# Six and four modulation rows turned to columns by way of DRAM, in place of products on TensorE

## The chip, the cores and the metric

The kernel runs on one core of one Trainium2 chip. The metric is the device time of one execution in microseconds, as the median of a few runs. The engines are TensorE (PE in the profile, PEld its weight loads), VectorE (DVE), ScalarE (ACT), GpSimd (POOL) and SyncE (SP). DMAs are issued here by SyncE, ScalarE and GpSimd, each from its own queue, in the order of its program.

## The reference, cut to what matters

The reference is one step of a two-layer network over 384 tokens (128 context tokens and 256 latent ones) of 1024 features. Each layer is modulated: six vectors of 1024 numbers per conditioning (one for context tokens, one for latent ones) shift, scale and gate the tokens.

```
m = (silu(cond) @ mod_w[l] + mod_b[l]).reshape(2, 6, 1024)   # rows 0..5
h  = rms_norm(x, norm1_g[l]) * (1 + m[:, 1]) + m[:, 0]
x  = x + m[:, 2] * mixer(h)             # layer 1: attention and RWKV-7; layer 2: gated DeltaNet and attention
h2 = rms_norm(x, norm2_g[l]) * (1 + m[:, 4]) + m[:, 3]
x  = x + m[:, 5] * moe(h2)              # 64 experts, 6 of them per token, and a shared one
```

"Rows" below are these six vectors. `mod_w` is 24 MB for each layer: 24 pieces of 1 MB, each of which is multiplied with the two conditionings.

## The kernel before, in words

The program gives each engine its own order of instructions, written out by hand in one block per engine; semaphores alone tie them together. Tokens stand in columns: `xT` holds features on 128 partitions (8 features each) by 384 tokens. So the modulation is wanted as columns too: `mods[p, row, j, c]`, feature 8p + j of row and conditioning c.

**How a row is made.** SyncE loads the pieces of all weights, in one fixed order (`weight_pieces`), through a ring of six slots; a load waits until the products that used its slot have released it (`ring_released`). For a row s of layer l, `mod_rows_part` (L657) multiplies four pieces, each with two halves of 512 features and two parts of the sum, into four strips of 32 partitions of one PSUM bank: of each strip, two partitions hold the two conditionings. At the fourth piece the engine drains and signals `mod_rows_ready`. ScalarE copies the bank to SBUF (`save_rows` L1417, `save_next_rows` L1413). Then `turn_mods` (L674) makes columns of it: for each of 8 j and two halves a product with the saved rows as weights and a two-column selector as moving data, which also adds the two parts of the sum. These 16 products leave 128 x 16 numbers in PSUM.

**Where that stands.** Rows 0 and 1 of layer 1 come first. Rows 2 to 5 of layer 1 are spread over the six blocks of layer 1's input projection (`projection`, L700), since their weights come through the same ring: after a block the pieces of `MOD_PIECES` follow, and a row that is complete is turned after the next block, into bank 7. After the last block stand the last turn, two neighbour steps (`near`) for the token shift, and a barrier of TensorE, ScalarE and VectorE (`phase_end`). Before the barrier VectorE adds the bias to rows 2 to 5 (`add_bias`, L1838) from bank 7 into `mods`. They are first read at layer 1's output projection.

The six rows of layer 2 are spread over the six units of RWKV (`rwkv`, L906), which is a chain of small products: a unit is one tile of 128 tokens in one direction, and its work inverts triangular blocks in five levels of products and joins, with copies by ScalarE and additions by VectorE in between. Row u is multiplied during unit u (`unit_mods`) into bank 1, and turned in the next unit, between the products of level 2 and the decay sums (`decay_sums`, L880), into bank 0; ScalarE copies the result to `next_mods` (`save_next_mods` L1423). The sixth is turned in the last unit, after the products of level 1. At the hand-over from unit u to u + 1 ScalarE copies the next rows out of bank 1, TensorE turns four token matrices through banks 0 to 3 (`turn_unit`, L892), and ScalarE copies two of the results (L1608, L1609) and then the solutions of the unit (L1652), for which TensorE waits.

Layer 2 begins with a barrier and `add_bias(1, 0, 6)`, which reads `next_mods`.

Attention of layer 1 (`attend`) follows its projection: ScalarE first issues ten DMAs (cached keys and values, RWKV's parameters, two outputs), then copies the turned queries; 24 scores follow, each with a maximum by VectorE, an exponential by ScalarE and a turn and a product by TensorE.

## Time and profile before

| What | us |
| --- | --- |
| median of three runs | 2525.47 |
| their range | 2519.80 to 2529.96 |
| the profiled execution, from its first to its last instruction (span) | 2522.8 |
| TensorE busy in it | 2063.3 (82%) |
| VectorE busy | 795.7 (32%) |
| ScalarE busy | 373.1 (15%) |

The page gives the profiled execution's time as its span; what may lie around it is not shown there. The mean granted clock of TensorE is 0.911 of its full speed. Modulation and layer 1's projection end at some 213 us, its attention at 268, RWKV at 598; the routed experts of layer 1 take from some 720 to 1330, after which layer 2 goes the same way with its own mixer. The experts' weights come at about 400 GB/s.

In the rows below, a row of a timeline gives start, duration, engine, line of the kernel, operation, what is written from what, the shape and the number of instructions merged, and in brackets the idle time before it with what ended that. One product of 32-bit numbers is two instructions in the trace, so that 16 products read x32. Line 648 is the one line in the kernel that issues most products, and 1810, 1818, 1824 and 1377 are such helpers too; what a row is must be told by its tiles and shapes. In the rows, `ring,cond` is a row's product, `consts,arena` or `consts,params` of 128x2 with 128*64 weights is a turn of rows.

### The profile page before, as it was taken

How to read it: one execution, taken by the hardware profiler on the slowest of the kernel's cores; microseconds unless marked ns; L12 is line 12 of the kernel's file. 1: busy time of each engine (PE TensorE's matmuls, PEld its weight loads, DVE VectorE, ACT ScalarE, POOL GpSimd, SP SyncE). 2: the span in 40 equal slices, each digit the busy share in tenths (PEclk: the TensorE clock that was granted, in tenths of full speed). 3: DMA queues.
4: the chain of work that ended last, by engine and by line, in shares of the span. 5: the costliest groups of instructions: out<-in, count | busy, mean ns of one | idle time of the engine just before them, and what ended most of it. 6: DMA issues, size and time to landing. Idle time of an engine off the chain costs nothing.

```text
span 2522.8 us, 37334 instructions
## 1 busy us (share of the span) xinstructions
PE 2063.3 (82%) x15513; PEld 1416.7 (56%) x15513; DVE 795.7 (32%) x1674; ACT 373.1 (15%) x851; POOL 333.0 (13%) x380
## 2 busy tenths in 40 slices
PE   4997899998788888889836998677878888988882
PEld 2445577778655556556523445666755555655551
DVE  1134345562321111111133465555241111111114
ACT  1002322220111111111100124111011111111110
POOL 0000233440011111111100000232001111111100
PEclk8997889998789999999977999788879999999996
DMA  7542222213249999999980122000036999999994
GB/s 305 215 152 73 84 95 96 69 69 105 92 154 412 390 403 394 407 410 398 397 338 34 67 84 76 1 2 10 8 124 221 415 397 403 401 403 403 385 385 180
DMA packets 122402, 571.21 MB, mean 226 GB/s; under 512 B 26352, under 2 KB 30064, under 8 KB 70768
## 3 DMA queue, kind: packets, MB, share of 16 engines
q1 hardware_dynamic: 85392, 496.07, 50.1%
q0 software_dynamic: 26624, 56.67, 5.9%
q10 hardware_dynamic: 10208, 15.95, 1.8%
q8 instruction: 128, 2.10, 0.3%
q14 instruction: 50, 0.41, 0.0%
HBM read 564.36 MB, written 46.20 MB: 242 GB/s over the span
## 4 chain that ended last, share of the span: by engine, by line
PE 55%; DMA 27%; DVE 10%; issue 3%; ACT 1%; PEld 1%; SPq 1%; ACTq 0%; PEldq 0%; POOL 0%; DVEq 0%; POOLq 0%
PE bank L648 51%; DMA ring<-in_exp_w_up 16%; DMA ring<-in_exp_w_down 7%; DVE arena L1810 5%; DMA mixed<-choice_rows 2%; PEld bank L648 1%; PE bank L1277 1%; DVE mixed L1810 1%; DVE hT L1815 1%; PE bank L793 1%; DVE xT L1818 1%; PE bank L897 1%; DMA rope<-in_rope 1%; SPq L356 1%; DMA ring<-in_exp_w_gate 0%
## 5 line engine op out<-in xcount | busy, mean ns | idle before, releaser
L648 PE MATMUL bank<-ring,arena 128*64 128x256 f32 (+4 forms) x5264 | 890.5, 434 | 148.4 <-DMA ring<-in_exp_w_up 65.7
L648 PEld LDWEIGHTS bank<-ring,arena 128*64 128x64 f32 (+2 forms) x5264 | 539.2, 151 | 445.4 <-issue 351.2
L1824 DVE COPY arena<-bank 128x512 f32<-128x512 f32 (+3 forms) x291 | 153.5, 532 | 828.3 <-PE bank L648 453.4
L648 PE MATMUL bank<-arena 64*64 64x64 f32 (+8 forms) x5972 | 335.4, 242 | 52.5 <-DVE arena L1810 37.1
L648 PEld LDWEIGHTS bank<-arena 64*64 64x64 f32 (+3 forms) x5972 | 300.1, 152 | 110.4 <-issue 80.4
L648 PE MATMUL bank<-ring,hT 128*128 128x512 f32 (+2 forms) x672 | 267.1, 555 | 20.3 <-DVE hT L1815 18.2
L648 PEld LDWEIGHTS bank<-ring,hT 128*128 128x128 f32 x672 | 127.3, 197 | 159.9 <-issue 138.8
L2620 POOL TENSOR_TENSOR arena<-arena,consts 64x256 f32<-64x256 f32 x144 | 113.4, 787 | 763.9 <-DVE arena L1824 388.7
L2634 POOL DMA_INDIRECT choice_rows<-arena x76 | 76.3, 1004 | 695.2 <-DVE arena L1824 695.2
L2628 POOL DMA_INDIRECT arena<-token_rows,arena x76 | 77.8, 1023 | 589.3 <-DVE arena L1814 558.5
L1818 DVE SCALAR_TENSOR_TENSOR arena<-bank,arena 128x256 f32<-128x256 f32 (+2 forms) x90 | 45.0, 500 | 343.1 <-PE bank L648 342.8
L648 PE MATMUL bank<-hT,ring 128*128 128x384 f32 x384 | 130.9, 503 | 1.6 <-DVE hT L1824 1.6
L1750 ACT COPY arena<-bank 128x256 f32<-128x256 f32 x76 | 28.4, 374 | 668.9 <-PE bank L1304 668.9
L648 PEld LDWEIGHTS bank<-hT,ring 128*128 128x128 f32 x384 | 105.2, 276 | 23.8 <-issue 4.6
L1810 DVE TENSOR_TENSOR arena<-arena,bank 128x256 f32<-128x256 f32 (+3 forms) x198 | 81.4, 447 | 117.0 <-PE bank L648 114.7
L1810 DVE TENSOR_TENSOR arena<-arena 128x512 f32<-128x512 f32 (+7 forms) x117 | 91.4, 788 | 42.1 <-DMA arena<-choice_rows 34.8
L648 PE MATMUL bank<-arena,consts 128*128 128x512 f32 (+3 forms) x204 | 80.2, 537 | 28.0 <-ACT arena L1377 13.0
L1277 PE MATMUL bank<-consts,arena 128*128 128x128 f32 x608 | 80.6, 277 | 9.7 <-issue 9.7
L1756 ACT COPY arena<-bank 128x512 f32<-128x512 f32 x76 | 44.5, 585 | 281.9 <-PE bank L648 281.9
L1349 PE MATMUL bank<-consts,arena 128*128 128x128 f32 x48 | 10.7, 420 | 82.3 <-DVEq L2579 82.3
L1277 PEld LDWEIGHTS bank<-consts,arena 128*128 128x128 f32 x608 | 70.9, 144 | 11.5 <-issue 11.3
L648 PE MATMUL bank<-ring,cond 128*32 128x512 f32 x384 | 54.4, 670 | 27.8 <-DMA rope<-in_rope 19.6
(169 smaller groups left out, 1429.2 us busy)
## 6 DMA issues: line engine op xcount, KB each, us to landing
ring<-in_exp_w_gate SPq DMA_DIRECT2D x128, 1024.0 KB, 10.2
ring<-in_exp_w_up SPq DMA_DIRECT2D x128, 1024.0 KB, 11.5
ring<-in_exp_w_down SPq DMA_DIRECT2D x128, 1024.0 KB, 11.8
ring<-in_mod_w SPq DMA_DIRECT2D x48, 1024.0 KB, 6.0
ring<-in_od_w_in SPq DMA_DIRECT2D x14, 1024.0 KB, 8.0
arena<-choice_rows POOLq DMA_DIRECT2D x4, 3072.0 KB, 14.2
ring<-in_ev_w_in SPq DMA_DIRECT2D x10, 1024.0 KB, 10.2
ring<-in_ev_w_out SPq DMA_DIRECT2D x4, 1024.0 KB, 4.8
```

The costliest lines, as they stand in the source:

```text
L356: sp.dma_start(slot(n).rearrange("p (c k) -> p c k", c=c), src[l, bass.ds(expert[r], 1)].rearrange("e (p c) n -> (e p) c n", c=c))\
L648: return nc.tensor.matmul(out, lhsT, rhs, start=start, stop=stop, **kw)
L793: last = nc.tensor.transpose(bank[2 + u % 2][:, k * P:(k + 1) * P], A.p[:, u % DEPTH, k * P:(k + 1) * P], C["ident"])
L1277: last = nc.tensor.transpose(bank[c // 4][:, (c % 4) * P:(c % 4 + 1) * P], g_x[u % 2][:, c * P:(c + 1) * P], C["ident"])
L1750: nc.scalar.copy(g_ht[u % 2], heads(bank[4][:, 0:2 * P], 2)).then_inc(sem("ht_saved"), 1)
L1756: nc.scalar.copy(g_y[u % 2][:, 0:512], bank[5][:, :]).then_inc(sem("slots_saved"), 1)
L1810: return nc.vector.tensor_tensor(out, a, b, op)
L1818: return nc.vector.scalar_tensor_tensor(out=out, in0=a, scalar=s, in1=b, op0=op0, op1=op1)
L1824: return nc.vector.tensor_copy(out, a)
L2620: last = nc.gpsimd.tensor_tensor(inv.off[k % 2][g][p, :, :], inv.nt[g][p, :, p], mask, ALU.mult)
L2628: nc.gpsimd.indirect_dma_start(g_x[u % 2], None, x_rows[l], rows, bounds_check=NTOK - 1, oob_is_err=False).then_inc(sem("gathered", u % 2) ...
L2634: nc.gpsimd.indirect_dma_start(y_rows[l], rows, g_y[u % 2], None, bounds_check=TOP_K * NTOK - 1, oob_is_err=False).then_inc(sem("scattered ...
```

## The change

Two turns stay on TensorE, those of rows 0 and 1 of layer 1. The ten others are gone, with the six copies to `next_mods`. In their place ScalarE, after it has saved a row's strips, waits for that copy and issues two stores into a DRAM tensor, `modulation_rows[layer, row, c, 4, 512]`, one for each conditioning, four partitions of 2 KB each (`store_rows`). Later it waits for these stores and issues one fetch (`fetch_rows`) that reads the row back as columns: 128 partitions by 4 runs of 8 numbers, into a new SBUF tile `mod_raw[p, row, c, part, j]`. VectorE adds the two parts of the sum in a new operation and then the bias as before.

So that the four partitions of a conditioning stand in the order of the sum's part and then the half, the strips of a row's products change from 64 x half + 32 x part to 64 x part + 32 x half, for all rows but the first two.

```
+            def store_rows(l, s, rows):
+                act.wait_ge(sem("mod_rows_saved"), 6 * l + s + 1)
+                for c in range(2):
+                    load(mod_dram[l, s, c], rows[c::32, :], sem("mod_rows_stored"))
+            def fetch_rows(l, s):
+                act.wait_ge(sem("mod_rows_stored"), 32 * (s - 1 if l == 0 else 5 + s))
+                src = mod_dram[l, s].rearrange("c (i h) n -> (c i) (h n)", i=2).rearrange("q (p j) -> p q j", j=J)
+                load(mod_raw[:, s, :, :, :].rearrange("p c i j -> p (c i) j"), src, sem("mod_raw_loaded"))
...
 # TensorE, mod_rows_part
-                            o = 64 * half + 32 * i
+                            o = 64 * half + 32 * i if (l, s) in ((0, 0), (0, 1)) else 64 * i + 32 * half
 # TensorE, projection: after each block, and after the last
-                        for s in owed:
-                            turn_mods(0, s, 7, 2 * J * s, mod_rows[s % 2]).then_inc(sem("mods_turned"), 1)
 # TensorE, decay_sums and, for the last unit, rwkv
-                if u:
-                    turn_mods(1, u - 1, 0, 2 * J, next_rows)
...
-                        turn_mods(1, u, 0, 2 * J, next_rows)
 # ScalarE, save_rows
-                if s >= 2:
+                if s in (2, 3):
                     act.wait_ge(sem("mods_turned"), s - 1)
+                elif s > 3:
+                    act.wait_ge(sem("mod_rows_stored"), 32 * (s - 3))
 # ScalarE, projection, after a block's copies
+                        if i:
+                            for s in rows_done_after(i - 1):
+                                fetch_rows(0, s)
                         for s in rows_done_after(i):
                             save_rows(s)
+                            store_rows(0, s, mod_rows[s % 2])
 # ScalarE, attend, before the first exponentials
+                    for s in rows_done_after(len(EVEN_BLOCKS) - 1):
+                        fetch_rows(0, s)
 # ScalarE, rwkv: before the units, after level 2 of the last unit, and at each hand-over
+                store_rows(1, 0, next_rows)
...
-                        act.wait_ge(sem("gate_ready"), 1)
-                        save_next_mods(u)
+                        fetch_rows(1, u)
...
-                        save_next_mods(u)
+                        fetch_rows(1, u)
                         save_next_rows(u + 1).then_inc(sem("mod_rows_saved"), 1)
                         save_turned(u + 1)
+                        store_rows(1, u + 1, next_rows)
 # VectorE, add_bias: columns from mod_raw but for rows 0 and 1 of layer 1
+                    link(nc.vector.tensor_tensor(mods[:, a:b, :, :].rearrange("p s j c -> p s c j"),
+                                                 mod_raw[:, a:b, :, 0, :], mod_raw[:, a:b, :, 1, :], ALU.add))
 # VectorE, start of layer 2
+                    dve.wait_ge(sem("mod_raw_loaded"), 16 * 10)
 # VectorE, end of the projection, and attend after the maximum of score 10
-                    dve.wait_ge(sem("mods_turned"), 6)
-                    add_bias(0, 2, 6)
...
+                    if A.even and u == 10:
+                        dve.wait_ge(sem("mod_raw_loaded"), 16 * 4)
+                        add_bias(0, 2, 6)
```

The rest of the diff moves no instruction: short helpers (`mm`, `tt`, `stt`, `copy`, `f`) are replaced by the calls that they wrapped, so that lines are told apart, and the semaphores of layer 2's mixer are replaced by those of RWKV's with the counts carried on. SyncE's and GpSimd's orders stay as they were.

TensorE, in an RWKV unit after the first, from the products of levels 1 and 2 to the joins of level 2 (`arena 64x64`); `ring,cond` is a piece of the next row, `64x2` is a turn of rows, `params,consts` and `128x2` are the decay sums. Before:

```order
L648 MATMUL bank<-ring,cond 32x512 x4
L648 MATMUL bank<-arena 64x64 x48
L648 MATMUL bank<-consts,params 64x2 x16
L648 MATMUL bank<-params,consts 128x512 x2
L648 MATMUL bank<-consts,params 128x2 x4
```

and now:

```order
L666 MATMUL bank<-ring,cond 32x512 x4
L816 MATMUL bank<-arena 64x64 x48
L876 MATMUL bank<-params,consts 128x512
L877 MATMUL bank<-params,consts 128x512
L879 MATMUL bank<-consts,params 128x2 x4
```

The 16 products of the turn are gone; the decay sums follow the products of level 2 directly.

ScalarE, at the hand-over from one RWKV unit to the next: the level's copies, the next rows from bank 1 (`params<-bank`), the two turned matrices (`ring<-bank`), the solutions (64x4x64). Before:

```order
L1580 COPY arena<-bank 128x256 x4
L1424 COPY next_mods<-bank 128x16
L1415 COPY params<-bank 128x512
L1608 COPY ring<-bank 128x4x128
L1609 COPY ring<-bank 128x4x128
L1652 COPY arena<-bank 64x4x64 x4
```

and now:

```order
L1582 COPY arena<-bank 128x256 x4
L1375 DMA mod_raw<-modulation_rows 128x4x8
L1401 COPY params<-bank 128x512
L1610 COPY ring<-bank 128x4x128
L1611 COPY ring<-bank 128x4x128
L1375 DMA modulation_rows<-params 4x512 x2
L1655 COPY arena<-bank 64x4x64 x4
```

The small copy has become the issue of the last row's fetch, and the issues of two stores stand between the turned matrices and the solutions.

VectorE, from the last neighbour step of the projection into the attention loop; `128x1` are the maxima of scores. Before:

```order
L1810 TENSOR_TENSOR arena<-arena 128x256
L1810 TENSOR_TENSOR mods<-bank,mod_b 128x64
L1818 SCALAR_TENSOR_TENSOR mods<-mods,gains 128x16
L1824 COPY arena<-bank 128x128 x3
L1821 TENSOR_REDUCE arena<-bank 128x1 x6
```

and now, first at the end of the projection and then in the loop:

```order
L1923 TENSOR_TENSOR arena<-arena 128x256
L2044 COPY arena<-bank 128x128 x3
L1818 TENSOR_REDUCE arena<-bank 128x1 x6
...
L1818 TENSOR_REDUCE arena<-bank 128x1 x5
L1838 TENSOR_TENSOR mods<-mod_raw 128x4x2x8
L1840 TENSOR_TENSOR mods<-mods,mod_b 128x64
L1845 SCALAR_TENSOR_TENSOR mods<-mods,gains 128x16
```

The bias has moved behind the eleventh maximum, with one more operation ahead of it.

## Rows read from the trace of the kernel before

**Rows 1.** The page: span, and the chain that ended last by engine.

```profile
span 2522.8 us, 37334 instructions
...
PE 55%; DMA 27%; DVE 10%; issue 3%; ACT 1%; PEld 1%; SPq 1%; ACTq 0%; PEldq 0%; POOL 0%; DVEq 0%; POOLq 0%
```

**Rows 2.** Groups by shape on PE, 90 to 215 us: count, busy us, mean ns.

```profile
L648 PE MATMUL bank<-ring,cond 128*32 128x512 f32 x104 | 13.4, 631 | 1.7 <-ACT arena L1421 1.5
L648 PE MATMUL bank<-consts,arena 128*64 128x2 f32 x128 | 8.3, 260 | 1.1 <-ACT arena L1421 0.8
```

**Rows 3.** Windows: length; busy PE, PEld, DVE, ACT, POOL; PEclk, DMA share, GB/s.

```profile
100.00:150.00 50.00, 49.50 (x191) 23.10 (x193) 19.24 (x27) 3.57 (x10) 0.00 (x0) 1.00 0.38 140
```

**Rows 4.** Timeline of PE in layer 1's projection: turns and their successors.

```profile
117.30 2.09 PE L648 MATMUL bank<-consts,arena 128*64 128x2 f32 x32
119.32 1.92 PE L648 MATMUL bank<-ring,cond 128*32 128x512 f32 x16
...
199.61 2.78 PE L648 MATMUL bank<-ring,cond 128*32 128x512 f32 x24
203.14 2.09 PE L648 MATMUL bank<-consts,arena 128*64 128x2 f32 x32 [0.75 <-ACT arena L1421]
205.16 1.99 PE L648 MATMUL bank<-arena,consts 128*128 128x256 f32 x8
```

**Rows 5.** Timeline of DVE at the end of that projection.

```profile
211.74 0.43 DVE L1810 TENSOR_TENSOR arena<-arena 128x256 f32<-128x256 f32 x1
...
212.56 0.18 DVE L1818 SCALAR_TENSOR_TENSOR mods<-mods,gains 128x16 f32<-128x16 f32 x1
```

**Rows 6.** Timeline of PE in the second RWKV unit.

```profile
358.14 2.09 PE L648 MATMUL bank<-consts,params 128*64 128x2 f32 x32
360.16 2.60 PE L648 MATMUL bank<-params,consts 128*128 128x512 f32 x4
```

**Rows 7.** Windows from a turn's end to the level's next wait, four units.

```profile
360.16:368.82 8.66, 8.39 (x95) 6.89 (x93) 1.66 (x5) 0.63 (x2) 0.47 (x2) 0.61 0.00 0
410.17:420.00 9.83, 9.57 (x94) 7.38 (x93) 1.65 (x5) 0.61 (x2) 0.72 (x2) 0.53 0.00 1
460.98:468.09 7.11, 6.85 (x95) 4.83 (x93) 2.55 (x6) 0.57 (x2) 1.53 (x3) 0.80 0.01 2
509.20:514.93 5.73, 5.46 (x95) 4.28 (x93) 1.65 (x5) 0.62 (x2) 0.46 (x2) 1.00 0.02 4
```

**Rows 8.** Timeline of ACT at the first hand-over between units.

```profile
327.91 0.84 ACT L1580 COPY arena<-bank 128x256 f32<-128x256 f32 x2 [4.60 <-PE bank L648]
...
328.71 0.61 ACT L1415 COPY params<-bank 128x512 f32<-128x512 f32 x1
331.44 0.58 ACT L1608 COPY ring<-bank 128x512 f32<-128x512 f32 x1 [2.12 <-PE bank L897]
...
332.39 0.64 ACT L1652 COPY arena<-bank 64x256 f32<-64x256 f32 x2
```

**Rows 9.** Timeline of PE at the same hand-over.

```profile
329.46 1.07 PE L897 MATMUL bank<-consts,params 128*128 128x128 f32 x8
...
332.82 1.14 PE L648 MATMUL bank<-arena 64*64 64x64 f32 x16 [0.35 <-ACT arena L1652]
```

**Rows 10.** DMA issues on ACT's queue: start, time of the issue itself.

```profile
41.46 0.39 ACTq L1389 DMA_DIRECT2D params<-in_a_qn  x1
41.88 0.61 ACTq L1389 DMA_DIRECT2D params<-in_a_kn  x1
...
43.53 2.93 ACTq L1389 DMA_DIRECT2D params<-in_b_ka  x1
...
217.93 1.45 ACTq L1389 DMA_DIRECT2D out_v_a<-arena  x1
```

**Rows 11.** Timeline of DVE in layer 1's attention: maxima of scores 12 and 13.

```profile
236.50 1.02 DVE L1821 TENSOR_REDUCE arena<-bank 128x1 f32<-128x384 f32 x2 [1.69 <-PE bank L648]
```

**Rows 12.** DMA issues by line: tile, count, KB, median us to landing.

```profile
params<-in_a_qn ACTq DMA_DIRECT2D x1, 256.0 KB, 17.1
```

More of the change, by code:

```diff
@@ L645, in _ @@
             used = [0]
-            def mm(out, lhsT, rhs, start=True, stop=True, **kw):
-                return nc.tensor.matmul(out, lhsT, rhs, start=start, stop=stop, **kw)
             def end_phase():
@@ L678, in turn_mods @@
                     for half in range(2):
-                        last = mm(bank[b][64 * half:64 * (half + 1), o + 2 * j:o + 2 * j + 2], buf[:, j::J], strips[half])
+                        last = nc.tensor.matmul(bank[b][64 * half:64 * (half + 1), o + 2 * j:o + 2 * j + 2], buf[:, j::J], strips[half], start=True, stop=True)
                 return last
@@ L697, in norm @@
                 for c in range(J):
-                    last = mm(bank[1][:, 0:NTOK], C["ones"], squares[:, c, :], c == 0, c == J - 1)
+                    last = nc.tensor.matmul(bank[1][:, 0:NTOK], C["ones"], squares[:, c, :], c == 0, c == J - 1)
                 last.then_inc(sem("sumsq_ready"), 1)
@@ L823, in blocks @@
                     p = block_rows(b)
-                    last = mm(out[p, h, :], lhsT[p, h, :], rhs[p, h, :])
+                    last = nc.tensor.matmul(out[p, h, :], lhsT[p, h, :], rhs[p, h, :], start=True, stop=True)
                 return last
@@ L832, in turn_blocks @@
                             p = block_rows(b)
-                            last = mm(inv.out[g]["turned"][p, h, :], inv.off[0][g][p, h, :], C["ident"][p, p])
+                            last = nc.tensor.matmul(inv.out[g]["turned"][p, h, :], inv.off[0][g][p, h, :], C["ident"][p, p], start=True, stop=True)
                     last.then_inc(inv.sem("turned", g), 1)
@@ L977, in rwkv @@
                         for j in range(4):
-                            last = mm(bank[4 + g][first, 64 * j:64 * j + 64], inv.tt[g][first, j, :],
-                                      r_rs[first, 2 * j + g, :])
+                            last = nc.tensor.matmul(bank[4 + g][first, 64 * j:64 * j + 64], inv.tt[g][first, j, :],
+                                      r_rs[first, 2 * j + g, :], start=True, stop=True)
                         last.then_inc(sem("u_ready"), 1)
@@ L983, in rwkv @@
                         for j in range(4):
-                            last = mm(bank[6 + g][second, 64 * j:64 * j + 64], nr[g][first, j, 0, second],
-                                      r_us[first, 2 * j + g, :])
+                            last = nc.tensor.matmul(bank[6 + g][second, 64 * j:64 * j + 64], nr[g][first, j, 0, second],
+                                      r_us[first, 2 * j + g, :], start=True, stop=True)
                         last.then_inc(sem("cross_ready"), 1)
@@ L991, in rwkv @@
                         for j in range(4):
-                            last = mm(bank[4 + g][second, 64 * j:64 * j + 64], inv.tt[g][second, j, :],
-                                      r_rs[second, 2 * j + g, :])
+                            last = nc.tensor.matmul(bank[4 + g][second, 64 * j:64 * j + 64], inv.tt[g][second, j, :],
+                                      r_rs[second, 2 * j + g, :], start=True, stop=True)
                         last.then_inc(sem("u_ready"), 1)
@@ L1034, in delta @@
                             o = ((i * TILES + t) * 2 + d) * 4
-                            last = mm(bank[6][:, o:o + 4], C[m], d_g[:, t, d, :])
+                            last = nc.tensor.matmul(bank[6][:, o:o + 4], C[m], d_g[:, t, d, :], start=True, stop=True)
                 last.then_inc(sem("gsum_ready"), 1)
@@ L1112, in output_projection @@
                     for c in range(J):
[L1113 removed]
+                        last = nc.tensor.matmul(bank[j][:, 0:NTOK], rows(n + c // 2, 2, D)[:, c % 2, j::J], hT[:, c, :], c == 0,
                                   c == J - 1)
@@ L1140, in product @@
                     for c in chunks:
-                        last = mm(bank[b][:, 0:NTOK], w_[:, c, half::2], hT[:, c, :], c == 0, c == J - 1)
+                        last = nc.tensor.matmul(bank[b][:, 0:NTOK], w_[:, c, half::2], hT[:, c, :], c == 0, c == J - 1)
                     return last
@@ L1213, in picks @@
                         part = half_rows(u, j)
-                        last = mm(bank[7][part, o:o + 3], g_one[u % 2][:, t, part], g_tab[:, t, r, :], t == 0,
+                        last = nc.tensor.matmul(bank[7][part, o:o + 3], g_one[u % 2][:, t, part], g_tab[:, t, r, :], t == 0,
                                   t == TILES - 1)
@@ L1235, in result @@
                     for c in range(J):
-                        last = mm(bank[6 + k % 2][:, 0:NTOK], w_[:, c, half::2], hT[:, c, :], c == 0, c == J - 1)
+                        last = nc.tensor.matmul(bank[6 + k % 2][:, 0:NTOK], w_[:, c, half::2], hT[:, c, :], c == 0, c == J - 1)
                     last.then_inc(sem("gu_ready"), 1)
@@ L1316, in output @@
                                 part = half_rows(u, j)
-                                last = mm(bank[5 + half][part, :], g_ht[u % 2][:, c, part],
+                                last = nc.tensor.matmul(bank[5 + half][part, :], g_ht[u % 2][:, c, part],
                                           rows(loops[l] + PIECE_AT["down", u, j], 2, D)[:, c, 512 * half:512 * (half + 1)],
@@ L2263, in rwkv @@
                         src = heads(bank[6 + g][:, 0:256], 4)
-                        last = copy(y, src) if first_visit else tt(y, y, src, ALU.add)
+                        last = nc.vector.tensor_copy(y, src) if first_visit else nc.vector.tensor_tensor(y, y, src, ALU.add)
                     if u in RWKV_KEEPS:
@@ L2499, in one_hot @@
                 place = g_pos[:, :, UNITS[u][0]:UNITS[u][0] + n].unsqueeze(3).broadcast_to([P, TILES, n, slots])
-                tt(out, where, place, ALU.is_equal).then_inc(sem("one_hot_ready"), 1)
+                nc.vector.tensor_tensor(out, where, place, ALU.is_equal).then_inc(sem("one_hot_ready"), 1)
             def index(l, u):
```

500 lines of the change are left out of this document (244 added, 256 removed).

## The prediction

> **What bounds the kernel now.** I read the page's chain first, then the stretches in which the change sits. The chain ends on TensorE for 55% of a span of 2522.8 us [rows 1]; the expert stages, where it ends on weight loads, hold nothing that the change touches. The reader should look for two stretches. In layer 1's projection TensorE works 49.50 of 50 us at the full granted clock while the DMA engines are 0.38 busy [rows 3]: TensorE itself is the limit, not the weights. In RWKV the work of one unit follows the last through TensorE, and the turns of the modulation rows stand between two pieces of it with no idle time noted before or after [rows 6]. So a piece of TensorE work taken out of either stretch should come off the end, unless something behind it is late.
>
> **What goes from TensorE.** Ten turns go, each 16 products of two columns, which the trace shows as 32 instructions. In the projection 128 of them, four turns, stand in one group [rows 2]. A turn costs 119.32 - 117.30 = 2.02 us from its start to the next piece's [rows 4]. Three of the four are such; the last also waits for ScalarE's copy of the rows: the part before it ends at 199.61 + 2.78 = 202.39 and the neighbour products start at 205.16, 2.77 us later [rows 4]. Sum 3 x 2.02 + 2.77 = 8.83 us. The neighbour products need nothing from the turned rows. The cover on which this rests is that the next block's weights are there in time; with the DMA engines 0.38 busy I count no new wait.
>
> The six turns of layer 2's rows in RWKV are each 360.16 - 358.14 = 2.02 us [rows 6], 12.12 in all. What comes next in five of them, the decay sums, needs the sigmoid that ScalarE computes; no idle time is noted before 360.16 or 358.14, and by the code the sigmoid's input is ready a whole level earlier, so I let the sums move up by the full 2.02. In the sixth the gate products move up.
>
> **What goes from VectorE.** The bias of rows 2 to 5 leaves the path to the end of the projection: the last neighbour step ends at 211.74 + 0.43 = 212.17, the bias at 212.56 + 0.18 = 212.74 [rows 5]. That is 0.57 us. It comes back in the attention loop at score 10 as three linked operations, by the same rows some 0.86 us. At scores 12 and 13 VectorE has sat idle for 1.69 us on TensorE [rows 11], so I cost it at 0; without that cover it is 0.86. Layer 2's bias gains one operation of the same kind, about 0.29 us, beside ScalarE's squares of the norm, which do not read it: 0, at most 0.3.
>
> **What is added on ScalarE's queue.** Ten rows, each with two stores and one fetch: 30 DMA issues. In the projection ScalarE waits far more than it works (3.57 of 50 us busy, [rows 3]), and those of rows 2 to 5 end long before the barrier: 0. In RWKV three issues per unit stand where ScalarE is on the path. The fetch comes before the copy of the next rows (328.71 in [rows 8]), on which TensorE's turning of the tokens at 329.46 also waits; that one noted no idle time [rows 9], and the copy ends at 329.32, so 0.14 us are free. The two stores come before the copies at 332.39 [rows 8], and there TensorE does wait for ScalarE, 0.35 us at 332.82 [rows 9].
>
> An issue occupies ScalarE's sequencer, not its arithmetic: the issue at 41.46 lies beside work already handed over. An issue into an empty queue took 0.39 us although it had 1024 pieces (a_qn), the next behind it 0.61 [rows 10]. Nearest to the fetch, alone in its queue with 512 pieces, is the 0.39. It can start once the second copy of 327.91 is handed over, about 328.33, and ends at 328.72, where the copy started before: no loss, some tenths at most. The stores follow that fetch, so I take 0.61 each: from 331.44 to 332.66, against 332.39, a loss of 0.27. I charge 0.3 per unit; five hand-overs give 1.5 us. The ends: 0 with 0.39 for each; with the 1.45 and the 2.93 us that issues took behind many others [rows 10] it is the rival below. Behind the fetch's wait on ScalarE queue the unit's copies, for which TensorE waits; the stores it awaits were issued a unit, some 50 us, earlier, so I count no waiting.
>
> The fetch of row 5 comes at the start of attention, right behind the 1.45 us issue, but beside three copies of the scores' operands: 0, at most 1.5. It must land before score 10, which comes shortly before 236.50 [rows 11], some 14 us after the issue. The nearest transfer, 1024 pieces in a busy queue, took 17.1 us [rows 12]; half the pieces, half of that. If it were late, VectorE would hold all later scores: 2 to 3 us at most by the row.
>
> **The clock.** After the turn, the same stretch of unit work (decay sums and the next joins) took 5.73 us at clock 1.00 in one unit, but 8.66, 9.83 and 7.11 us in three others, at 0.61, 0.53 and 0.80 [rows 7]: TensorE fell from 2.4 to 1.2 GHz in them, after 2 us of products two columns wide. The excess is 2.93 + 4.10 + 1.38 = 8.41 us. Since one unit shows no fall after the same turn, the turn alone does not decide it. Ends: -8.4 if all three go, +8.2 if two units more get a fall like the worst. I take one of three gone, -2.8.
>
> The Trainium skill (TensorE: Matmul & The Clock Gate, Part 1) says that the clock follows how busy TensorE has recently been, with half rate as the default. By it, a stretch without the thin work would keep its clock in all three, and the sum would be -28.4 instead of -22.8 us. The trace agrees that there are two levels, but not that the turn brings the fall each time.
>
> **Sum.** -8.83 - 0.57 - 12.12 + 1.5 - 2.8 = -22.8 us. The profiled span, 2522.8, lies 2.7 below the runs' median of 2525.47, and inside their 2519.80 to 2529.96; I take the difference from the median: 2502.7, say 2503 us. Without the clock's term it is 2505.5.
>
> **Rivals.**
> 1. *ScalarE's issues hold the units* (the other side). If each issue lasts x us, the fetch delays the copy of the rows by about x - 0.4 and the two stores the next copies by 2x - 0.9: 3x - 1.3 per unit. The gain apart from the clock is 21.5 us, 4.3 for each of the five; from x = 1.87 on the change loses. At 2.93 it is 7.5 a unit: 2525.5 - 21.5 + 37.5 = 2541.5. For it: issues of 2.93 and 1.45 us exist, and the weights' loads run in the same stretch. Against: those two came when four and nine loads stood before them in ScalarE's own queue; here it is one. At 1.45 it is 3.05 a unit: 2519, no change.
> [...]
> 2. *The projection's gain is given back* by weights that are now late, or RWKV's by VectorE's chain: half of the 21 us left, 2515. For it: a unit has waits on VectorE too. Against: [rows 3], and that VectorE's waits there are for TensorE's own products.
> 3. *The other order of the strips costs overlap.* The row products now go to strips 0, 64, 32, 96 instead of 0, 32, 64, 96. 104 of them take 13.4 us although each lasts 631 ns, so some five run at once [rows 2]. The 320 affected take about 41 us now; if the overlap halved, that is +41: 2544; it outweighs the gain from a factor of 1.5. Nothing in the trace speaks for it but that no row has this order; four different strips stay in turn.
>
> **How the numbers follow.** Forecast 0.75, with a range of its own of 2490 to 2512. Rival 1 at 1.0 to 1.87 us an issue, and rival 2: 0.18 together, 2513 to 2525. Rival 1 beyond that 0.04, rival 3 0.03. 0.5% of the time is 12.6 us, about what a measurement of this kernel can tell from no change (its three runs spread over 10 us); so faster means under 2512.8. Faster 0.75, same 0.18, slower 0.07. For 8 in 10 the range reaches from 2490 (all falls of the clock gone, and two tenths of a per cent of run to run) to 2518, into rivals 1 and 2.
>
> **What would show it.** Right: after the first 50 us no product two columns wide on TensorE but the decay sums'; attention starts some 9 us earlier, by the first transposes after the barrier; from there to the output projection another 10 to 14 us are gone; fetch and store issues of 0.4 to 0.6 us. Wrong: idle time before TensorE's turning of tokens or before the products at each unit's hand-over, put down to ScalarE, of over 1 us; issues over 1 us there; idle time of VectorE on mod_raw at score 10; more stretches at half clock in RWKV than the three; row products with a longer stretch for the same count.

## The result, and the profile after

The changed kernel takes 2488.24 us (median of four runs, 2485.08 to 2490.48) against 2525.68 us (2519.80 to 2529.96) of the kernel before beside it. The ratio is 0.9854, with a 95% interval of 0.9837 to 0.9871: 37.4 us less. Forecast were 2503 us, 22.8 less, in a range of 2490 to 2518. The direction was right; the gain is 1.6 times the forecast (37.4 / 22.8), and the time lies 2 us below the range.

The page of the changed kernel, to be read beside [rows 1]:

```profile
span 2486.8 us, 36721 instructions
...
PE 55%; DMA 27%; DVE 10%; issue 3%; ACT 1%; PEld 1%; SPq 1%; ACTq 0%; PEldq 0%; POOL 0%; DVEq 0%; POOLq 0%
```

Nothing has changed in what the chain ends on. So the place must be found by stages. Starts of the same instructions, read from TensorE's timelines, give the lengths below; the third and fourth columns are two later profiles of the same changed kernel, which show how far one profile can be trusted.

| stretch, us | before | after | after, second | after, third |
| --- | --- | --- | --- | --- |
| first product of the projection to first turn of attention | 157.66 | 146.71 | 146.70 | 146.72 |
| from there to the first decay sums of RWKV | 65.32 | 62.90 | 64.97 | 65.16 |
| first to second sums | 33.65 | 34.71 | 31.65 | 31.60 |
| second to sixth sums (four units) | 197.34 | 180.58 | 180.14 | 180.20 |
| sixth sums to output projection | 89.03 | 86.24 | 84.83 | 84.84 |
| output projection to the end of the span | 1924.57 | 1921.54 | 1927.34 | 1921.45 |

The projection gives 10.95 us, the four full units of RWKV some 17 (four turns of 2.02 among them), and the stretch from the sixth sums to the output projection 2.8 to 4.2. Attention's 2.4 in the first profile do not repeat, nor does the loss from first to second sums: together these two stretches give 1.4, 2.4 and 2.2 us, of which 2.02 are the turn ahead of the second sums. The rest of the kernel scatters by 3 us to either side.

**The end of the projection.** TensorE at the last two neighbour products and the first turns of attention:

```profile
198.54 0.67 PE L741 MATMUL bank<-arena,consts 128*128 128x256 f32 x2 [2.96 <-DVEq L1930]
200.83 1.09 PE L761 MATMUL bank<-consts,arena 128*128 128x128 f32 x4 [1.62 <-DVEq L312]
```

Attention starts at 200.83; before it was 212.89, and 1.1 us of that difference are already there at the projection's first product (54.12 against 55.23).

**The stretch behind the turn.** The windows of [rows 7], from the decay sums to the next wait, in all five units now (same columns):

```profile
298.44:304.17 5.73, 5.47 (x95) 4.27 (x93) 1.65 (x5) 2.47 (x5) 2.33 (x4) 1.00 0.14 57
343.33:349.06 5.73, 5.47 (x95) 4.27 (x93) 1.65 (x5) 2.46 (x5) 2.34 (x4) 1.00 0.16 63
389.39:395.12 5.73, 5.46 (x95) 4.28 (x93) 1.65 (x5) 2.47 (x5) 2.56 (x5) 1.00 0.01 4
434.19:439.92 5.73, 5.46 (x96) 4.28 (x93) 4.50 (x8) 2.41 (x5) 3.42 (x5) 1.00 0.15 58
479.02:484.75 5.73, 5.47 (x97) 4.28 (x94) 1.66 (x5) 2.47 (x5) 2.34 (x4) 1.00 0.15 60
```

All run at a granted clock of 1.00, 2.4 GHz; before, three of the four shown ran at 0.53 to 0.80. In the two later profiles the third stretch takes 7.42 us, the other four 5.7. Whether these stretches hold the whole loss is read from windows from sums to sums, first before, then after, then the first two units in the second profile after (length; TensorE's busy time; granted clock; DMA share; GB/s):

```profile
311.86:360.16 48.30, 45.29 (x738) 0.93 0.26 89
360.16:410.17 50.01, 46.27 (x755) 0.92 0.26 86
410.17:460.98 50.81, 48.58 (x770) 0.90 0.26 90
460.98:509.20 48.22, 45.85 (x770) 0.97 0.26 89
```

```profile
298.44:343.33 44.89, 41.72 (x707) 0.96 0.29 96
343.33:389.39 46.06, 42.82 (x723) 0.96 0.30 102
389.39:434.19 44.80, 42.43 (x739) 1.00 0.29 95
434.19:479.02 44.83, 42.43 (x740) 1.00 0.29 96
```

```profile
297.39:341.13 43.74, 40.27 (x707) 1.00 0.30 99
341.13:386.22 45.09, 41.31 (x724) 1.00 0.32 103
```

At a clock of 1.00 throughout, the four units take 43.74, 45.09, 44.80 and 44.83 us. With a turn of 2.02 they should take 45.8, 47.1, 46.8 and 46.9; before they took 2.5, 2.9, 4.0 and 1.4 more. In the last three that is the excess of [rows 7] (2.93, 4.10 and 1.38): to within 0.1 us they lost nothing beyond the stretch behind the turn. The unit from 311.86 is different. In it the next wait came after 5.72 us, at 317.58, as in the clean units now, and the clock stood at 1.00 until 346. It fell behind a wait for VectorE, over 30 us behind the turn, to 0.67 from 346 to 351 and 0.64 from there to 356:

```profile
346.34 2.43 PE L648 MATMUL bank<-arena,ring 128*128 128x64 f32 x16 [1.58 <-DVE ring L1810]
```

The changed kernel has the same wait. In its first profile a fall followed (44.89 us for the unit), in the two later ones none.

**The hand-over.** ScalarE's queue with the fetch and the stores, to be read beside [rows 8]:

```profile
359.39 0.84 ACT L1582 COPY arena<-bank 128x256 f32<-128x256 f32 x2 [4.60 <-PE bank L816]
359.86 0.36 ACTq L1375 DMA_DIRECT2D mod_raw<-modulation_rows  x1
360.26 0.59 ACT L1401 COPY params<-bank 128x512 f32<-128x512 f32 x1
362.99 0.59 ACT L1610 COPY arena<-bank 128x512 f32<-128x512 f32 x1 [2.14 <-PE bank L887]
363.00 0.50 ACTq L1375 DMA_DIRECT2D modulation_rows<-params  x1
363.47 0.59 ACT L1611 COPY arena<-bank 128x512 f32<-128x512 f32 x1
363.53 0.49 ACTq L1375 DMA_DIRECT2D modulation_rows<-params  x1
364.09 0.64 ACT L1655 COPY arena<-bank 64x256 f32<-64x256 f32 x2
```

The issues lie beside the copies, as the sequencer's work. What TensorE waits for ScalarE's solutions ([rows 9] has one such wait) adds up over five hand-overs; the waits in RWKV, before and after (waited for: us in total, times, longest):

```profile
PE bank L648 <- ACT arena L1652: 2.0, 5, 0.5
```

```profile
PE bank L973 <- ACT arena L1655: 2.3, 5, 0.5
```

Five hand-overs cost 0.3 us together.

**Score 10 in attention.** VectorE's first of three operations on rows 2 to 5, then the line on the fetches among the DMA issues (KB each, median us to landing):

```profile
221.71 0.22 DVE L1838 TENSOR_TENSOR mods<-mod_raw 128x64 f32<-128x64 f32 x1
```

```profile
mod_raw<-modulation_rows ACTq DMA_DIRECT2D x10, 16.0 KB, 5.0
```

No idle time is noted before it: the last fetch, issued at 206.92, was long there. The three operations end at 222.40 and the next maximum follows at 222.43; before the one after that VectorE waits 1.16 us for TensorE.

### The profile page after: what moved, and what is told of

Read it like the earlier page. It is cut to its first block, busy times and chain, and to the rows that moved or that the text cites. A ratio compares the mean times of both kernels' runs of the same rounds, so it can differ in the third digit from the quotient of the medians.

```text
span 2486.8 us, 36721 instructions
## 1 busy us (share of the span) xinstructions
PE 2028.5 (82%) x15193; PEld 1383.8 (56%) x15193; DVE 796.2 (32%) x1676; ACT 373.9 (15%) x845; POOL 333.3 (13%) x380
## 4 chain that ended last, share of the span: by engine, by line
PE 55%; DMA 27%; DVE 10%; issue 3%; ACT 1%; PEld 1%; SPq 1%; ACTq 0%; PEldq 0%; POOL 0%; DVEq 0%; POOLq 0%
DMA ring<-in_exp_w_up 17%; PE bank L1278 12%; PE bank L713 8%; PE bank L1306 6%; DMA ring<-in_exp_w_down 6%; PE bank L816 5%; PE bank L1102 4%; DMA mixed<-choice_rows 2%; PE bank L1130 2%; PE bank L666 2%; DMA ring<-in_exp_w_gate 1%; PE bank L1266 1%; PE bank L696 1%; PE bank L1137 1%; PEld bank L713 1%
## 5 line engine op out<-in xcount | busy, mean ns | idle before, releaser
L1278 PE MATMUL bank<-ring,arena 128*64 128x256 f32 (+1 forms) x4096 | 564.7, 384 | 93.4 <-DMA ring<-in_exp_w_up 56.5
L1278 PEld LDWEIGHTS bank<-ring,arena 128*64 128x64 f32 (+1 forms) x4096 | 415.2, 148 | 245.0 <-issue 157.4
L1306 PE MATMUL bank<-ring,arena 128*64 128x512 f32 (+1 forms) x1024 | 286.7, 618 | 52.4 <-DMA ring<-in_exp_w_down 51.4
L1306 PEld LDWEIGHTS bank<-ring,arena 128*64 128x64 f32 (+1 forms) x1024 | 100.7, 151 | 186.7 <-issue 182.7
L816 PE MATMUL bank<-arena 64*64 64x64 f32 x4032 | 148.4, 228 | 32.4 <-DVE arena L2107 16.9
L816 PEld LDWEIGHTS bank<-arena 64*64 64x64 f32 x4032 | 136.2, 142 | 65.0 <-issue 58.4
L2539 DVE COPY arena<-bank 128x512 f32<-128x512 f32 x76 | 52.6, 692 | 357.8 <-PE bank L1266 357.8
L2545 DVE COPY arena<-bank 128x512 f32<-128x512 f32 x76 | 52.6, 692 | 292.8 <-PE bank L1306 292.8
L2552 DVE SCALAR_TENSOR_TENSOR arena<-bank,arena 128x256 f32<-128x256 f32 x76 | 36.8, 484 | 287.7 <-PE bank L1278 287.7
L1102 PE MATMUL bank<-hT,ring 128*128 128x384 f32 x256 | 88.5, 510 | 1.6 <-DVE hT L2373 1.6
L1102 PEld LDWEIGHTS bank<-hT,ring 128*128 128x128 f32 x256 | 80.4, 315 | 9.4 <-issue 4.9
```

The source lines that it names most:

```text
L816: last = nc.tensor.matmul(out[p, h, :], lhsT[p, h, :], rhs[p, h, :], start=True, stop=True)
L1102: last = nc.tensor.matmul(bank[j][:, 0:NTOK], rows(n + c // 2, 2, D)[:, c % 2, j::J], hT[:, c, :], c == 0, c == J - 1)
L1278: last = nc.tensor.matmul(bank[2 + u % 2][part, o:o + FF], g_xt[u % 2][:, c, part], rows(loops[l] + PIECE_AT[kind, u, j], J, FF)[:, c, :], ...
L1306: last = nc.tensor.matmul(bank[5 + half][part, :], g_ht[u % 2][:, c, part], rows(loops[l] + PIECE_AT["down", u, j], 2, D)[:, c, 512 * half ...
L2539: nc.vector.tensor_copy(g_xt[u % 2][:, 4:8, :], heads(bank[1][:, :], 4)).then_inc(sem("xt_saved"), 1)
L2545: nc.vector.tensor_copy(g_y[u % 2][:, 512:1024], bank[6][:, :]).then_inc(sem("slots_saved"), 1)
```

## The experiments

The theory after these readings: the ten turns cost their own 20 us and, in the stretches behind them, some 11 us more in which TensorE ran at 1.2 GHz. The rivals: the clock of two single profiles differs by chance; or any 2 us of work in those places costs as much.

**The turns' products put back.** The changed kernel, in which TensorE again does six groups of 16 products two columns wide in RWKV; nobody reads them.

```
+            def extra():
+                for j in range(J):
+                    for half in range(2):
+                        nc.tensor.matmul(bank[0][64 * half:64 * (half + 1), 16 + 2 * j:18 + 2 * j], next_rows[:, j::J], strips[half], start=True, stop=True)
 # decay_sums, after the wait for zw_sum; and once before the gate products of the last unit
+                if u:
+                    extra()
```

> The changed kernel (2488.2 us), but TensorE again does the six groups of 16 two-column products at the places in RWKV where the turns stood; nobody reads what they write. Theory (the thin products themselves take TensorE's clock down in the stretch behind them): 6 x 2.02 = 12.1 us for the products and about 8 to 11 us for stretches at 1.2 GHz, 2508 to 2512 us. Rival (the clock of the two profiled executions differed by chance or for something else in the change): 12.1 us alone, 2500 us.

2513.72 us (ratio to before 0.9956, 0.9939 to 0.9974): 25.5 more than the changed kernel's 2488.24, of which 12.1 are the products' own, and a little above the theory's 2508 to 2512. The windows from sums to sums have before's clock and lengths again, within 0.4 us but for the last:

```profile
301.61:350.15 48.54, 45.36 (x738) 0.93 0.26 89
350.15:400.54 50.39, 46.24 (x754) 0.92 0.26 86
400.54:451.56 51.02, 48.30 (x771) 0.91 0.27 90
451.56:498.39 46.83, 44.44 (x770) 1.00 0.28 93
```

So the loss of clock comes back with these products and is no chance of one profile. Only the last of the four shows the plain cost, 46.83 - 44.83 = 2.00 us. In the stretches behind the five groups ahead of the sums, the next wait came after 5.73, 8.82, 9.81, 5.72 and 7.21 us; before it was 5.72, 8.66, 9.83, 7.11 and 5.73.

**Wide products in their place.** The same, with four products of 512 columns in a group.

```
-                for j in range(J):
-                    for half in range(2):
-                        nc.tensor.matmul(bank[0][64 * half:64 * (half + 1), 16 + 2 * j:18 + 2 * j], next_rows[:, j::J], strips[half], start=True, stop=True)
+                for j in range(4):
+                    nc.tensor.matmul(bank[0][:, :], C["ident"], next_rows[:, :], start=True, stop=True)
```

> As the kernel with the thin products put back, but each group of 16 two-column products is replaced by four products 512 columns wide, which last about as long (4 x 0.49 = 1.95 us at the full clock). Theory (thin work takes the clock down, wide work does not): 6 x 1.95 = 11.7 us and no more, 2500 us, with the units' stretches at a granted clock of 0.97 to 1.00. Rival (any work in that place costs what the turns cost, or the clock is chance): the same time as with the thin products, within 3 us.

2513.50 us (0.9943, 0.9922 to 0.9964). Taken alone this speaks for the rival, but a group was mis-sized. I had taken 0.49 us for a product, which is the length of one of its two instructions. A group lasted 3.54 us, six of them 21.2 of the 25.3 us added. The first of these rows is the group, the second its successor:

```profile
349.39 3.70 PE L874 MATMUL bank<-params,consts 128*128 128x512 f32 x8
352.93 1.02 PE L882 MATMUL bank<-params,consts 128*128 128x512 f32 x2
```

And three of its four units kept the full clock, each 48.2 to 48.5 us, which is 44.8 to 45.1 and one group of 3.54, within 0.2 us (the first, 49.90 us, was at 0.93):

```profile
349.39:397.90 48.51, 44.74 (x731) 1.00 0.28 96
397.90:446.13 48.23, 45.87 (x748) 1.00 0.27 89
446.13:494.62 48.49, 46.08 (x747) 1.00 0.27 89
```

**Wide products of the right length.**

```
-                for j in range(4):
-                    nc.tensor.matmul(bank[0][:, :], C["ident"], next_rows[:, :], start=True, stop=True)
+                for n in (512, 512, 128):
+                    nc.tensor.matmul(bank[0][:, 0:n], C["ident"], next_rows[:, 0:n], start=True, stop=True)
```

> The four wide products of the run before last about twice as long as meant: 349.39 to 352.93, 3.54 us a group, 0.885 us for 512 columns, so its 2513.5 us holds 6 x 3.54 = 21.2 us of added products. Here a group is two products of 512 columns and one of 128, 2.0 us, as long as the turn. Theory (thin work takes TensorE's clock down behind it, wide work does not): 2488.2 + 12 = 2500 us, units of 46.8 us each from sums to sums with no half-clock stretch. Rival (any 2 us of work in that place costs what the thin group costs): 2511 to 2514 us.

2502.67 us (0.9907, 0.9887 to 0.9927): 15.4 more than the changed kernel beside it (2487.28, below) for 12 us of work, and 11.0 less than with the two-column products, which last as long (12.4 by the ratios to before, 0.0049 x 2526); the two intervals lie apart. Two of its units are at 1.00, two still lost something:

```profile
298.66:347.09 48.43, 45.26 (x713) 0.93 0.28 91
347.09:394.10 47.01, 43.25 (x730) 1.00 0.30 98
394.10:442.53 48.43, 46.06 (x746) 0.96 0.27 88
442.53:489.30 46.77, 44.37 (x745) 1.00 0.28 93
```

So it is the kind of work, not its length, that costs 11 us. The place shows it too. Behind the wide groups, here and in the run before, the sums and joins took 5.62 to 5.86 us in all ten cases. Behind two-column products they took over 7 us in 10 of 15 (three before, three with the products put back, four with layer 1 alone, below), and in the changed kernel's three profiles in 2 of 15. The same 40 products of the second unit, first behind two-column work, then behind wide work:

```profile
354.34 4.21 PE L816 MATMUL bank<-arena 64*64 64x64 f32 x80
```

```profile
351.73 2.77 PE L816 MATMUL bank<-arena 64*64 64x64 f32 x80
```

The two units that still lost did so elsewhere: the first behind the wait of 1.58 us for VectorE, as with two-column work, and the third within its group, behind a wait of 1.57 us (the group took 3.49 us instead of 2.0). The 3 us beyond the wide work's own length are also within the intervals of the two times. The two groups also differ in output partitions (64 against 128) and in the number of products, each with its weight loads (16 against 3, and the 16 products' loads fill their 2.00 us); which difference matters these runs do not separate.

**One layer at a time.** First rows 2 to 5 of layer 1 through DRAM and layer 2's rows by TensorE, then the reverse.

```
 # layer 1 only: strips, turn, copy and bias of layer 2 as before
+                    turn_mods(1, u - 1, 0, 2 * J, next_rows)
...
-                        fetch_rows(1, u)
+                        save_next_mods(u)
...
-                        store_rows(1, u + 1, next_rows)
 # layer 2 only: turns after the blocks and bias before the barrier as before
+                        for s in owed:
+                            turn_mods(0, s, 7, 2 * J * s, mod_rows[s % 2]).then_inc(sem("mods_turned"), 1)
...
-                            store_rows(0, s, mod_rows[s % 2])
```

> Only layer 1's rows 2 to 5 are turned through DRAM; layer 2's six are turned by TensorE as before. Theory: the traces put 11 us of the gain into the start and the projection (9.4 us of turns and bias, 1.7 us of clock) and 2.4 us into attention, where nothing but the clock differs: 2512 to 2515 us. Rival (the larger gain in RWKV also hangs on layer 1, by a later clock or by the weights being there sooner): 2505 us or less.

2512.18 us (0.9945, 0.9926 to 0.9964): 13.8 less than the 2525.95 of before beside it. The projection's stretch is 146.87 us, as in the changed kernel; attention's is 65.53, so nothing of that stage belongs to the change. Its units, with the turns as before, took 48.44, 48.63, 50.82 and 46.84 us: which of them lose differs from profile to profile.

> Only layer 2's six rows are turned through DRAM; layer 1's rows 2 to 5 are turned by TensorE as before. Theory: 12.1 us of turns and 8 to 11 us of clock go, and the issues at the hand-overs cost nothing: 2502 to 2506 us. If the issues cost the 0.3 us per hand-over that the prediction charged and the clock gave only 2.8 us: 2512 us.

2503.84 us (0.9905, 0.9884 to 0.9927): 22.1 less. The two gains add up to 35.9, nearly the whole of 37.4. The projection, with its turns as before, took 160.17 us in this profile, 2.5 more than in that of before (granted clock 0.61 against 0.81 from 205 to 215 us): what the falls cost behind the same turns varies by that much.

**Issues doubled.** Each store and fetch of layer 2 is issued twice.

```
+                if l:
+                    for c in range(2):
+                        load(mod_dram2[l, s, c], rows[c::32, :], sem("extra_stored"))
...
+                if l:
+                    load(mod_raw2[:, s, :, :, :].rearrange("p c i j -> p (c i) j"), src, sem("extra_loaded"))
...
+                        act.wait_ge(sem("extra_stored"), 32 * (u + 1))
```

> The changed kernel with each of layer 2's stores and fetches issued twice (to a second scratch and a second tile): at a hand-over two more stores of 0.50 us ahead of the copies for which TensorE waits, and one more fetch of 0.36 us. If an issue on ScalarE's queue is on the path there once the slack is used up: 5 x 1.0 = 5 us, up to 7 with the fetches, 2493 to 2495 us. If issues beside copies cost nothing: 2488 us. If they pile up, as the first rival had it (over 1.87 us each): over 2510 us.

2506.02 us (0.9916, 0.9897 to 0.9935): 18.7 more than the changed kernel beside it: far more than the first two expectations, less than the third. TensorE at the same hand-over:

```profile
363.50 1.06 PE L889 MATMUL bank<-consts,params 128*128 128x128 f32 x8 [0.80 <-ACT params L1403]
...
368.00 1.14 PE L975 MATMUL bank<-arena,ring 64*64 64x64 f32 x16 [1.50 <-ACT arena L1663]
369.08 2.90 PE L903 MATMUL bank<-arena 64*128 64x256 f32 x16
```

The waits themselves are as expected once the slack is gone: 0.80 + 1.50 - 0.48 = 1.82 us, about 9 for five hand-overs. But behind such a wait TensorE falls to 1.2 GHz (granted clock 0.50 to 0.51 from 370 to 374): the 64x256 products take 2.90 us here and 3.17 to 3.78 at the other four hand-overs, 2.00 at full clock, and this unit as a whole was at 0.87.

```profile
345.07:398.22 53.15, 47.59 (x723) 0.87 0.27 88
```

So a microsecond of waiting cost two here, and the issues of the change fit with little to spare.

**Stores later.** Behind the unit's last copies.

```
-                        store_rows(1, u + 1, next_rows)
...
+                    if more:
+                        store_rows(1, u + 1, next_rows)
```

> The changed kernel with layer 2's stores issued behind the unit's last copies instead of ahead of them, so that at five hand-overs TensorE's wait for ScalarE goes from 0.48 back to 0.35 us. By the trace's wait alone 0.7 us are gained, 2487 us, which cannot be told from the changed kernel. If the wait of 0.13 us more were what takes the clock down in a unit: 2 us or more gained, 2485 us.

2487.31 us (0.9851, 0.9836 to 0.9866), and TensorE's waits at the five hand-overs are 0.35, 0.48, 0.35, 0.48 and 0.35 us, those of the kernel before; in the changed kernel they were 0.46, 0.48, 0.46, 0.48 and 0.45. So the stores cost 0.1 us at three hand-overs, 0.3 in all and not the 0.7 expected, and the time cannot show that.

**Work in TensorE's waits around the start of attention.**

```
+            def filler(n):
+                for i in range(n):
+                    nc.tensor.matmul(bank[7][:, :], C["ident"], consts[:, 0:512], start=True, stop=True)
...
+                        if step:
+                            filler(3)
                         near(l, len(EVEN_BLOCKS) - 1, step)
...
+                if l == 0:
+                    filler(4)
```

> The changed kernel with products that nobody reads (512 columns wide, 0.885 us each at the full clock) in TensorE's waits at the end of the projection (three, where it was idle for 2.96 us) and ahead of the first scores (four, where it was idle for 4.25 us). Theory (TensorE's clock falls with its own idle time and thin work): it stays at 2.4 GHz from the end of the projection into the scores, which ran at 1.2 GHz for some 25 us; up to 7 us gained, 2481 to 2485 us. Rival (attention goes by ScalarE and VectorE): 2488 us, or up to 3 us more where the filler runs over.

2489.75 us (0.9853, 0.9830 to 0.9875), with 2487.28 of the changed kernel beside it: no gain in the time. Attention's stretch was 62.34 us at a clock of 0.79, against 62.90 to 65.16 us at 0.66 to 0.69 in profiles of the changed kernel. From the first product of the projection to the second sums it is 241.1 us, against 243.3 to 244.3 there. So 2 to 3 us, not the 7 hoped for, may have been gained in these stages. Only one profile says so and the time does not show it, so it stays open.

**The changed kernel again.**

> The changed kernel once more, for a second profile and a time beside the others. If the stretches at half clock are set by the program and not by chance, the five stretches from sums to sums in RWKV repeat within 0.5 us: 34.7, 44.9, 46.1, 44.8, 44.8. If they are chance, at least one differs by over 1 us. Time 2485 to 2491 us.

2487.28 us (0.9845, 0.9826 to 0.9865). Neither theory of this one holds fully. The four units from second to sixth sums took 43.74, 45.09, 46.49 and 44.82 us: the dips of 1.1 and 1.0 us in the first two units are gone, one of 1.7 us has come in the third, and the stretch ahead of them is 3 us shorter. So small dips do wander. The sum of the four, 180.14 against 180.58, hardly changes here; at full clock it would be 178.5.

**Work in the last unit's waits.** It has no next unit beside it, and TensorE waits more. Three products of the same kind, into bank 0, stand in two of its waits.

```
+                    if not more:
+                        filler(2)
                     level_products(inv, u, 3)
...
+                    if not more:
+                        filler(1)
                     for g in range(2):
                         pe.wait_ge(sem("cross_added"), 2 * u + g + 1)
```

> The changed kernel with three products that nobody reads (512 columns, 0.885 us each at the full clock) in the last unit of RWKV, in TensorE's waits for VectorE: two where it was idle for 1.90 us, one where it was idle for 1.41 us. Behind these waits 4 us and then 14 us ran at 1.2 GHz in both profiles of the changed kernel. Theory (idle time takes the clock down as thin work does, and work in its place keeps it): 5 to 8 us gained, 2480 to 2483 us. Rival (the clock there does not hang on these waits): 2488 us, or 1 to 2 us more where the products run over.

2483.18 us (0.9834, 0.9818 to 0.9851), and in a second comparison:

> The kernel with three wide products in the last unit's waits once more, beside the changed kernel on the same chip. Theory (they keep the clock behind them): 4 to 5 us below the changed kernel beside it, and the stretch from the last unit's decay sums to the output projection 81.4 us against 84.8 to 86.2. Rival (the first difference was scatter from call to call): within 2 us of it.

> The changed kernel, as the other side of the comparison: 2487 to 2488 us, the stretch from the last unit's decay sums to the output projection 84.8 to 86.2 us.

2485.23 us (0.9835, 0.9811 to 0.9859) beside 2487.39 us (0.9854, 0.9828 to 0.9880) of the changed kernel. TensorE behind the second wait, first in the changed kernel (its second profile), then with the products:

```profile
540.59 1.97 PE L981 MATMUL bank<-arena 64*64 64x64 f32 x16 [1.41 <-DVE arena L2256]
...
544.39 3.67 PE L988 MATMUL bank<-arena,ring 128*128 128x64 f32 x16
```

```profile
541.08 1.13 PE L874 MATMUL bank<-consts 128*128 128x512 f32 x2
542.56 1.14 PE L989 MATMUL bank<-arena 64*64 64x64 f32 x16 [0.36 <-DVE arena L2264]
...
544.67 2.00 PE L996 MATMUL bank<-arena,ring 128*128 128x64 f32 x16
```

The same products take half as long behind useless work as behind a wait. The two products in the first wait did not always keep the clock: in the second comparison a fall came behind the next wait (112 instructions of joins in 5.24 instead of 3.92 us), and the stretch was as short. The stretch from the last sums to the output projection is 81.39 and 81.40 us in its two profiles, against 84.83 to 86.24: 3.4 us at least. In the whole time it is 5.1 us in the first comparison and 2.2 in the second, where 4 to 5 were expected, with intervals that overlap, so that it is shown by the stage and not by the time. Its two medians are the lowest here.

## Why the prediction was right or wrong

*Turns and bias in the projection, -8.83 and -0.57: right.* The stretch shrank by 10.95 in all three profiles. The rest, 1.6, is clock that I had not counted: behind the second turn the row products took 2.73 us and the first half of the next block 7.98 (first two rows), now 1.92 and 7.13.

```profile
148.79 2.73 PE L648 MATMUL bank<-ring,cond 128*32 128x512 f32 x16
151.45 7.98 PE L648 MATMUL bank<-ring,hT 128*128 128x512 f32 x16
```

```profile
143.41 1.92 PE L666 MATMUL bank<-ring,cond 128*32 128x512 f32 x16 [0.25 <-issue]
145.26 7.13 PE L713 MATMUL bank<-ring,hT 128*128 128x512 f32 x16
```

*Six turns in RWKV, -12.12: right*, by the clean unit's 2.00 us a turn.

*Issues on ScalarE's queue, +1.5: too much by 1.2.* The durations were right (0.36 and 0.50 us against 0.39 and 0.61), but they lie beside the copies. Rival 1 is out with issues of 0.4 to 0.5. (Its dearest case was not the dearest on that queue: right behind the 2.93 us issue of [rows 10], at 46.49, stands one of 8.85.) The Trainium skill (Perfetto Trace Analysis, DMA Instruction — HWDGE (DVE, Sync)) says that an issue holds the sequencer while its descriptors are written. The two stores of 0.50 and 0.49 us, one right behind the other at 363.00 and 363.53, agree with it. The doubled issues show that the danger was real one step further on.

*Score 10, row 5's fetch and layer 2's bias, 0: right* for the first two, by the rows above; for the third nothing in the stages speaks against it.

*Rival 2: out*, no stage gave anything back. *Rival 3: out*: 16 row products with the new order of strips take 1.92 us (143.41 above), those of [rows 4] took 1.92. (Its threshold was a little off: at a factor of 1.5 it costs 20.6 us, still less than the forecast gain of 22.8.)

*The clock, -2.8: here the prediction failed.* The step was "Since one unit shows no fall after the same turn, the turn alone does not decide it ... I take one of three gone". The size as measured is what the stages lost beyond the turns: attention and RWKV together shrank by 20.9, 23.8 and 23.5 us in the three profiles; less 12.12 for the turns, and with the 0.3 of the hand-overs, that is 9.1 to 11.9 of clock, and 1.6 in the projection. Putting the products back cost 13.4 us beyond their length, and 11.0 more than wide work of that length. With 10.7 to 13.5 in place of 2.8 and 0.3 in place of 1.5, the sum is -31.9 to -34.7.

What was wrong in the step is the inference. A turn does not bring the fall each time, and yet the falls go with the turns. Behind two-column products 10 of 15 stretches were slow, behind wide work none of ten, in the changed kernel 2 of 15. So all three falls of [rows 7] had to be taken as gone, the step's own lower end of -8.4; the three units they stand in did lose 2.9, 4.0 and 1.4 us to them and nothing more.

The rest of the term lies where the prediction put nothing: 1.6 us in the projection, 1.5 in the last unit, whose gate products took 4.25 us from 549.53 and now take 2.78, and 1.4 to 2.5 in the unit from 311.86. This last part is not shown to hang on the turn, since that unit fell behind a wait for VectorE, and did so with wide work in the turn's place too.

The Trainium skill (TensorE: Matmul & The Clock Gate, Part 1) says that half rate is the default and that activity lifts it. By it I had worked out -28.4 us and set it aside. The runs agree as far as they go: waits of 1.4 to 1.6 us were followed by 1.2 GHz in some places. That two-column work with no idle time noted was followed by it in 10 of 15 cases, and work 512 columns wide in the same place in none of ten, is what these runs add.

What is left of 37.4, 2.7 to 5.5 us, no stage explains: 1.1 are there before the projection's first product, which starts between 54.07 and 55.60 in versions with the same code up to there, and the stage behind the output projection, which the change does not touch, moves by 3 us to either side from profile to profile. It stays open.

## What to carry to other kernels

Before costing a removed piece of TensorE work by its own duration, look at the stretch behind each repetition of it and compare whole repetitions with their length at a granted clock of 1.00: what the piece, or a wait, does to the clock afterwards can be worth as much as the piece. A stretch that stays fast after the same piece once is no evidence that the slow ones would stay slow without it. And check what lies beside a DMA issue on the same engine before charging it: here 30 of them cost 0.3 us, and 18 more cost 19.

## What was not expected of the hardware

A wait of TensorE of 1.5 us in a chain of small products, some 4 us behind one of 0.65 to 0.80, was followed at all five hand-overs by 2.90 to 3.78 instead of 2.00 us for the same products, and 1.82 us of extra waiting at each cost 18.7 us, not 9. The other way round, 0.9 us of work that nobody reads, put into a wait of 1.41 us (with 1.8 us of it in an earlier wait, in the same runs), halved the time of what came next (3.67 to 2.00 us for 16 instructions), and the stretch as a whole became 3.4 us shorter. And 2 us of two-column products slowed the stretch behind them in 10 of 15 cases, 2 us of wide ones in none of five.
